# Delta rule's inversion: the transposed form of the inverse moves to the other half of the partitions

## The edit

XA stays with chunk c in half c of the partitions; XT, QQ, AV and a turned copy of kkh (kkF, made by DMA) now hold chunk c in half 1 - c. The products of a level follow: Q reads half c and writes half 1 - c; the two products with QQ read half 1 - c and write half c (for XA) and half 1 - c (for XT). A new product LT gives the transposed matrix in the other half, which XT's start was read from A4 before. ScalarE writes the unit matrix into XA and XT, and VectorE's operations on them touch only every second block of 2^level columns. The wait for the gates' store moves from VectorE to ScalarE, and the load of lnw and lnb waits for LT.

```diff
@@ -172,8 +172,8 @@
     ends = [[("mu", m), ("nm", m), ("yc", m), ("y2", m), ("vs", m), ("bv", m), ("sr", m), ("yn", m), ("yw", m),
              ("yb", m), ("yv", m), ("ob", m)] for m in range(MT)]
     for m in range(MT):
-        pe += [("A", m, j) for j in range(4)] + [("L", m), ("AV", m)]
-        act += [("AV", m, e) for e in range(2)]
+        pe += [("A", m, j) for j in range(4)] + [("L", m), ("LT", m), ("AV", m)]
+        act += [("eye", m, e) for e in range(2)] + [("AV", m, e) for e in range(2)]
         dve += [("A", m, j, e) for j in range(4) for e in range(2)]
         dve += [(name, m, k) for k in range(2) for name in ("x0", "xi")] + [(name, m, k) for k in range(2) for name in ("xt0", "xti")]
         for lv in range(1, LEVELS + 1):
@@ -365,6 +365,7 @@
         MM = at("mix", 44, "MM", [P, 2, R_PAIRS, R_HD])
         ST = at("gain", 0, "ST", [P, 2, R_PAIRS, R_HD])
         yy = [at("hid", 4, "yy0", [P, H1]), at("mix", 32, "yy1", [P, H1])]
+        kkF = [at("hid", 4, "kkF0", [P, H1]), at("mix", 32, "kkF1", [P, H1])]
         y2 = at("mix", 36, "y2", [P, H1])
         lnw = at("mix", 8, "lnw", [P, H1])
         lnb = at("mix", 12, "lnb", [P, H1])
@@ -460,6 +461,7 @@
         const_a = sem("const_a")
         const_b = sem("const_b")
         mask_step = sem("mask_step")
+        kk_in = sem("kk_in")
         lam_in = sem("lam_in")
         lam_step = sem("lam_step")
         lam_exp = sem("lam_exp")
@@ -912,7 +914,7 @@
                     bcast("rwkv_k_a_2", par[:], r_par_in)
                     pool.wait_ge(r_dve, RDVE["ka", m])
                     pool.dma_start(par[:], I["rwkv_r_k_2"].rearrange("o h n -> o (h n)").broadcast_to([P, H1])).then_inc(r_par_in, 16)
-                pool.wait_ge(r_pe, RPE["L", 0])
+                pool.wait_ge(r_pe, RPE["LT", 0])
                 bcast("rwkv_ln_w_2", lnw[:], r_ln_in)
                 bcast("rwkv_ln_b_2", lnb[:], r_ln_in)
 
@@ -1559,10 +1561,16 @@
                         last = nc.tensor.matmul(B[e][half[c], p * TC:(p + 1) * TC], kkrT[m][half[e], p, 0, half[c]],
                                                 bkT[m][half[e], p, 0, half[c]], start=True, stop=True)
                 RPE.mark(r_pe, last, "L", m)
+                wait(name_dve=("A", m, 1, 1))
+                for p in range(R_PAIRS):
+                    for e, c in quads:
+                        last = nc.tensor.matmul(B[2 + e][half[1 - c], p * TC:(p + 1) * TC], bkT[m][half[e], p, 0, half[c]],
+                                                kkrT[m][half[e], p, 0, half[c]], start=True, stop=True)
+                RPE.mark(r_pe, last, "LT", m)
                 wait(name_dve=("A", m, 3, 1))
                 for h in range(R_HEADS):
                     for c in range(2):
-                        last = nc.tensor.matmul(B[6 + h // 8][half[c], (h % 8) * TC:(h % 8 + 1) * TC], A4[h // 8][half[c], h % 8, 2],
+                        last = nc.tensor.matmul(B[6 + h // 8][half[1 - c], (h % 8) * TC:(h % 8 + 1) * TC], A4[h // 8][half[c], h % 8, 2],
                                                 vr[half[c], m, head(h)], start=True, stop=True)
                 RPE.mark(r_pe, last, "AV", m)
                 for lv in range(1, LEVELS + 1):
@@ -1571,7 +1579,7 @@
                         wait(name_dve=("X", m, lv - 1, k) if lv > 1 else ("xi", m, k))
                         for h in range(8 * k, 8 * k + 8):
                             for c in range(2):
-                                last = nc.tensor.matmul(B[k][half[c], (h % 8) * TC:(h % 8 + 1) * TC], A4[k][half[c], h % 8, 0],
+                                last = nc.tensor.matmul(B[k][half[1 - c], (h % 8) * TC:(h % 8 + 1) * TC], A4[k][half[c], h % 8, 0],
                                                         XA[half[c], h], start=True, stop=True)
                         RPE.mark(r_pe, last, "Q", m, lv, k)
                     for k in range(2):
@@ -1580,17 +1588,19 @@
                             cols = slice((h % 8) * TC, (h % 8 + 1) * TC)
                             if lv < LEVELS:
                                 for c in range(2):
-                                    nc.tensor.matmul(B[2 + k][half[c], cols], XT[half[c], h], QQ[half[c], h], start=True, stop=True)
+                                    nc.tensor.matmul(B[2 + k][half[c], cols], XT[half[1 - c], h], QQ[half[1 - c], h], start=True, stop=True)
                             for c in range(2):
-                                last = nc.tensor.matmul(B[4 + k][half[c], cols], QQ[half[c], h], XT[half[c], h], start=True, stop=True)
+                                last = nc.tensor.matmul(B[4 + k][half[1 - c], cols], QQ[half[1 - c], h], XT[half[1 - c], h],
+                                                        start=True, stop=True)
                         RPE.mark(r_pe, last, "XQ", m, lv, k)
                 wait(("AV", m, 1), ("XT", m, LEVELS, 1))
+                pe.wait_ge(kk_in, 32 * (m + 1))
                 for name, b0 in (("U", 0), ("W", 2)):
                     for h in heads:
                         for c in range(2):
-                            src = kkh[m][half[c], head(h)] if name == "U" else AV[half[c], h]
+                            src = kkF[m][half[1 - c], head(h)] if name == "U" else AV[half[1 - c], h]
                             last = nc.tensor.matmul(B[b0 + nat(h) // 8][half[c], (nat(h) % 8) * TC:(nat(h) % 8 + 1) * TC],
-                                                    XT[half[c], h], src, start=True, stop=True)
+                                                    XT[half[1 - c], h], src, start=True, stop=True)
                     RPE.mark(r_pe, last, name, m)
                 wait(("U", m, 1))
                 for p in range(R_PAIRS):
@@ -2333,10 +2343,25 @@
                 act.wait_ge(r_dve, RDVE["vs", m])
                 RACT.mark(r_act, nc.scalar.activation(rsm[:, 5], rsm[:, 4], ACT.Sqrt, bias=gn_eps, scale=1.0 / R_HD), "sd", m)
 
+            def half_turned(m):
+                for c in range(2):
+                    rows = [slice(TC * g, TC * g + TC) for g in (c, 1 - c)]
+                    act.dma_start(kkF[m][rows[0]], kkh[m][rows[1]]).then_inc(kk_in, 16)
+
+            act.wait_ge(r_pe, RPE["T", 1, 7])
+            half_turned(0)
             for m in range(MT):
+                if m == 0:
+                    for b in range(2):
+                        act.wait_ge(gate_out[b], 64)
+                for e, x in enumerate((XA, XT)):
+                    RACT.mark(r_act, nc.scalar.copy(x[:], eye64[:].unsqueeze(1).broadcast_to([P, R_HEADS, TC])), "eye", m, e)
                 act.wait_ge(r_pe, RPE["AV", m])
                 for e in range(2):
                     RACT.mark(r_act, nc.scalar.copy(AV[:, 8 * e:8 * e + 8].rearrange("p a s -> p (a s)"), B[6 + e]), "AV", m, e)
+                if m == 0:
+                    act.wait_ge(kk_in, 32)
+                    half_turned(1)
                 for name, dst, b0 in (("U", nU, 0), ("W", nW, 2)):
                     act.wait_ge(r_pe, RPE[name, m])
                     for q in range(2):
@@ -3117,6 +3142,7 @@
             wide = lambda t: t.unsqueeze(2).broadcast_to([P, R_HEADS, R_HD])
             over = lambda t: t.unsqueeze(1).broadcast_to([P, 8, TC])
             eight = lambda b: b.rearrange("p (a t) -> p a t", a=8)
+            blocks_of = lambda t, lv, e: t.rearrange("p h (n e w) -> p h n e w", e=2, w=1 << lv)[:, :, :, e]
             TT = nc.vector.tensor_tensor
 
             def step(ins, *name):
@@ -3282,19 +3308,19 @@
                                 mask2[:, :, 0:TC].unsqueeze(1).broadcast_to([P, 4, 2, TC]), ALU.mult), "A", m, j, e)
 
                 dve.wait_ge(r_pe, RPE["L", m])
-                if m == 0:
-                    for b in range(2):
-                        dve.wait_ge(gate_out[b], 64)
                 for k in range(2):
-                    h8 = slice(8 * k, 8 * k + 8)
-                    step(TT(XA[:, h8], eight(B[k]), over(level[:, 0, 0:TC]), ALU.mult), "x0", m, k)
+                    dve.wait_ge(r_act, RACT["eye", m, 0])
+                    x, l = blocks_of(XA[:, 8 * k:8 * k + 8], 0, 0), over(level[:, 0, 0:TC])
+                    step(TT(x, blocks_of(eight(B[k]), 0, 0), blocks_of(l, 0, 0), ALU.mult), "x0", m, k)
                     own("x0", m, k)
-                    step(TT(XA[:, h8], XA[:, h8], over(eye64[:]), ALU.add), "xi", m, k)
+                    step(TT(x, x, blocks_of(over(eye64[:]), 0, 0), ALU.add), "xi", m, k)
+                dve.wait_ge(r_pe, RPE["LT", m])
                 for k in range(2):
-                    h8 = slice(8 * k, 8 * k + 8)
-                    step(TT(XT[:, h8], A4[k][:, :, 0], over(level[:, 1, 0:TC]), ALU.mult), "xt0", m, k)
+                    dve.wait_ge(r_act, RACT["eye", m, 1])
+                    x, l = blocks_of(XT[:, 8 * k:8 * k + 8], 0, 1), over(level[:, 1, 0:TC])
+                    step(TT(x, blocks_of(eight(B[2 + k]), 0, 1), blocks_of(l, 0, 1), ALU.mult), "xt0", m, k)
                     own("xt0", m, k)
```

(8 more changed lines are left out.)

## What the kernel has to compute

```python
def step(S, inp):                       # one token; S is 64 x 64 for each of 16 heads
    r_t, w_t, k_t, v_t, kk_t, b_t = inp
    sa = jnp.einsum('bhvk,bhk->bhv', S, -kk_t)
    S = (S * w_t[:, :, None, :] + sa[..., None] * b_t[:, :, None, :]
         + v_t[..., None] * k_t[:, :, None, :])
    y = jnp.einsum('bhvk,bhk->bhv', S, r_t)
    return S, y
_, ys = lax.scan(step, S0, xs)          # over 256 tokens
```

## Baseline

| what | us |
| --- | --- |
| time, median of 3 runs | 3037.21 (3036.79 to 3040.31) |
| profiled execution: time; span | 3044.26; 3042.5 |
| PE busy in the span | 2973.4 (98%) |
| DVE busy; ACT busy | 1797.8 (59%); 1381.6 (45%) |
| granted TensorE clock, mean | 0.988 |
| delta rule, from its first matmul on the chain of waits to the first weight matmul after it | 2731.51 to 2845.96 |
| round m = 1, VectorE's four x0, xi and four xt0, xti | 2792.64 to 2797.95, 0.61 to 0.69 each |

### Profiler output for the unedited kernel

How to read it: one execution, slowest core, us unless ns; L and a number is a source line. 1 busy time by engine, 2 the same in 40 slices (tenths; PEclk the granted TensorE clock), 3 DMA queues, 4 the chain that set the end, 5 groups by cost and what they waited for, 6 DMA issues and landing times.

```text
span 3042.5 us, 46018 instructions
## 1 busy us (share of the span) xinstructions
PE 2973.4 (98%) x17935; PEld 2473.3 (81%) x17935; DVE 1797.8 (59%) x2046; ACT 1381.6 (45%) x1900; POOL 363.8 (12%) x421
## 2 busy tenths in 40 slices
PE   9999999999999997999999999999999999998899
PEld 7888788878888886888888888888888887878787
DVE  5555557655765666555555555556544666665765
ACT  5555444343443446444434444444544445550244
POOL 2000010980000766200000000000000000000000
PEclk9999999999999997999999999999999999999999
DMA  6555476765666886556656565655666667560264
GB/s 233 173 167 173 147 217 196 238 208 195 193 201 225 240 263 180 163 193 211 188 190 190 190 188 187 194 186 186 188 184 194 183 201 239 186 204 6 98 222 166
DMA packets 300807, 576.83 MB, mean 190 GB/s; under 512 B 21417, under 2 KB 40105, under 8 KB 298945
## 3 DMA queue, kind: packets, MB, share of 16 engines
q1 hardware_dynamic: 284400, 521.27, 54.1%
q0 software_dynamic: 10992, 43.07, 4.9%
q10 hardware_dynamic: 5218, 9.68, 0.9%
HBM read 546.18 MB, written 21.50 MB: 187 GB/s over the span
## 4 chain that ended last, share of the span: by engine, by line
PE 89%; POOL 5%; DVE 3%; ACT 2%; issue 1%; DMA 0%; ACTq 0%; DVEq 0%; POOLq 0%; SPq 0%
PE acc L961 26%; PE acc L968 25%; PE acc L962 25%; PE tp L976 2%; PE acc L1675 1%; PE acc L1682 1%; PE acc L1676 1%; POOL sb_t L756 1%; PE tp L1585 1%; POOL gA L758 1%; POOL gA L757 1%; PE acc L1583 1%; PE wk L1261 1%; DMA raw<-in_mlp_w_dram 0%; PE acc L1276 0%
## 5 line engine op out<-in xcount | busy, mean ns | idle before, releaser
L2418 DVE TENSOR_TENSOR wL<-raw,wH 128x1024 fp32r<-128x1024 f32 (+1 forms) x968 | 1201.9, 1250 | 1098.8 <-ACT wH L1740 1096.9
L1740 ACT CAST wH<-raw 128x1024 fp32r<-128x1024 f32 (+1 forms) x968 | 1009.5, 1046 | 1378.5 <-PE acc L968 1206.8
L961 PE MATMUL acc<-wH,xH 128*128 128x512 f32 (+1 forms) x2208 | 868.0, 394 | 0.1
L962 PE MATMUL acc<-wH,xL 128*128 128x512 f32 (+1 forms) x2208 | 857.0, 389 | 0.0
L968 PE MATMUL acc<-wL,xH 128*128 128x512 f32 (+1 forms) x2208 | 588.5, 388 | 5.8 <-DVE wL L2418 5.7
L961 PE MATMUL acc<-wH,hH 128*128 128x512 f32 x1472 | 576.3, 392 | 1.9 <-DVE hL L2473 1.9
L962 PE MATMUL acc<-wH,hL 128*128 128x512 f32 x1472 | 573.6, 390 | 0.0
L961 PEld LDWEIGHTS acc<-wH,xH 128*128 128x128 f32 x2208 | 416.0, 188 | 89.4 <-issue 3.8
L968 PEld LDWEIGHTS acc<-wL,xH 128*128 128x128 f32 x2208 | 413.4, 188 | 92.3 <-DVE wL L2418 6.7
L962 PEld LDWEIGHTS acc<-wH,xL 128*128 128x128 f32 x2208 | 416.2, 188 | 83.1 <-issue 0.5
L968 PE MATMUL acc<-wL,hH 128*128 128x512 f32 x1472 | 394.2, 390 | 0.0
(11 more groups left out here) (512 smaller groups left out, 2303.6 us busy)
## 6 DMA issues: line engine op xcount, KB each, us to landing
raw<-in_mlp_w_dram SPq DMA_DIRECT2D x512, 512.0 KB, 3.8
raw<-in_w_in_dram SPq DMA_DIRECT2D x192, 512.0 KB, 3.9
raw<-in_a_w_in_dram SPq DMA_DIRECT2D x96, 512.0 KB, 3.9
raw<-in_b_w_glu_dram SPq DMA_DIRECT2D x64, 512.0 KB, 3.5
raw<-in_a_w_out_dram SPq DMA_DIRECT2D x32, 512.0 KB, 3.7
raw<-in_w_out_dram SPq DMA_DIRECT2D x32, 512.0 KB, 4.3
raw<-in_w_proj_fox_dram SPq DMA_DIRECT2D x16, 512.0 KB, 5.6
raw<-in_w_proj_rwkv_dram SPq DMA_DIRECT2D x16, 512.0 KB, 4.8
```

Of the source, the lines that this page charges most:

```text
L961: nc.tensor.matmul(bank, aH[:, k, rows], wH[:, j % SPLIT, u, 0:n], start=k == 0, stop=False)
L962: nc.tensor.matmul(bank, aL[:, k, rows], wH[:, j % SPLIT, u, 0:n], start=False, stop=False)
L1740: nc.scalar.copy(wH[:, j % SPLIT, :, 0:n], raw[:, j % RAW, :, 0:n]).then_inc(high_done, 1)
L2418: nc.vector.tensor_tensor(wL[:, j % SPLIT, :, 0:n], raw[:, j % RAW, :, 0:n], wH[:, j % SPLIT, :, 0:n].bitcast(F32), ALU.subtract).then_inc ...
```

## On the chip

Change in run time: -0.15%.

The changed kernel takes 3033.25 us (median of 19 runs, 3029.27 to 3037.97) against 3037.32 us (19 runs): ratio 0.9985, 95% interval 0.9979 to 0.9991. It is faster, but by some 4 us and not by 18.5. The profiled execution of the kernel before is one of its longer ones, 7 us above its median, and that of the changed kernel 1 us above; so differences between the two profiles are larger than those of the medians.

What follows compares the result with a forecast made beforehand. TensorE and VectorE taking turns in the delta rule were taken as the bound, with Q ending last after the change; about 15 us (levels), 3 (entry) and 0.5 (last subtractions) make 18.5 us saved: 3018.5 us, range 3013 to 3026.

Steps and rivals of the forecast that it cites:

- products which use all four quarters run at 15 ns a matmul instruction: In each level, the two products with QQ use four quarters together: 1.9 to 2.1 us for their 128 instructions.
- Its 33 ns for products on two quarters: Before the change, products alternating between two quarters take 2.11 us for 64 instructions, 33 ns each.
- the levels' term of the sum: Delta rule's inversion: a level falls from 5.94 to about 4.0 us, 1.9 less; eight such levels save about 15 us.
- entry to the levels: Ahead of the levels, eight operations on half the columns save time; about 3 us net for both rounds.
- Q's two-quarter products would end last: In a level, VectorE's part falls to about 1.45 us, so Q's 2.0 us on TensorE end last.
- the forecast bound: In a level after the change, TensorE's Q, 2.0 us, outlasts VectorE's part; the level becomes about 4.0 us.
- VectorE's last subtractions: The last subtractions of the inversion, with halved columns, give 0.5 us.
- the rest would pass the gain on: After the delta rule: TensorE waits for this stage, so the 18.5 us should reach the kernel's end.
- The rival way to slower: TensorE stays at 0.21 us for 4 instructions throughout; level about 6.7 us, time about 3049 us; chance of slower 0.03.

## Looking back

### Why the prediction was wrong

The main cause of the measured outcome: in the levels (the doubling steps of the inversion, each with the product Q and then two products with QQ) the turns of TensorE and VectorE stopped being the limit, and the supply of TensorE's instructions became it: one block of 128 matmul instructions and 128 weight loads in about 3.6 us. A level has 192 matmul instructions, so it takes 5.4 us (21.66 us for four in the second round) where it took 5.94 before. With two heads merged in each matmul, that is with half the instructions for the same columns, the changed kernel took 3015.55 us and a level 3.63 us; the same merging left the kernel before at 3034.87 us and a level there at 5.70 us.

- The prediction said that products which use all four quarters run at 15 ns a matmul instruction, so that the 128 of a level's two products with QQ take about 1.9 us. The pace was right inside a block: in the second round the two products of the first level took 3.15 us (2793.19 to 2796.34) with a gap of 1.19 us in them, so 1.96 us without it. Its 33 ns for products on two quarters came from a time with the latency of the last one in it; by their starts they are 29.4 ns apart. That moved the forecast little.
- It then took that pace for a whole level of 192 instructions and got 4.0 us. This is the step that failed: the levels' term of the sum, 15 us, in which the supply of instructions stood at nothing. The 15 ns came from 60 matmul instructions in a row, less than a block. At that pace a block is used up in 1.9 us and the next comes after 3.6. Even a level's mean pace, with Q at 29 ns, would use up 128 of them in 2.5 us ((64 x 29 + 128 x 15) ns for 192). Each of the eight levels gained 0.5 us instead of the expected 1.9, so some 11 us in all did not come.
- The old pace hid this: 128 two-quarter matmul instructions at 29.4 ns take 3.76 us, just longer than a block's 3.6. Yet the profile before had the sign: two pauses of 1.20 and 1.07 us marked "issue", 128 matmul instructions apart, in the products behind M; the first stands in one that uses four quarters.
- It said that entry to the levels gains about 3 us over both rounds. Measured from the start of a round to the first product with QQ: 8.42 to 7.57 us, and 12.01 to 10.19, so 2.7 us. But a pause of 2.7 us then cuts the first of these products in the first round, and the new LT product adds 128 matmul instructions over the two rounds, a whole block. In that pause the next block's transfer began 3.6 us after TensorE had gone on, where it is 1.1 to 1.6 us in the second round, and from 2733 to 2738 the loads of lnw and lnb and the turned copy of kkh kept the DMA engines almost full (66.3% and 31.5% on their two queues). They may have held it back; no run took them away.
- Not in the prediction: the stretch between the two inversions became 1.3 us longer (18.51 to 19.84), as its pauses fell otherwise and add up to 3.2 us instead of 2.3; and the first inversion gained only 2.1 us against 5.6 in the second, of which 1.5 are a dip of the granted clock in the profile of the kernel before.
- It said that Q's two-quarter products would end last in place of VectorE. What ended last was neither, but the arrival of instructions: with VectorE's subtractions at full width again the two inversions took 68.9 us against 69.1. With two heads merged in each matmul the forecast bound, TensorE's own pace with Q in it, holds: no pause is left in a level of the second round, and VectorE is off the chain there.
- It gave 0.5 us to VectorE's last subtractions, and that came: from the last level's product to the start of U 0.83 and 0.84 us became 0.56 and 0.57 in the two rounds.
- That the rest would pass the gain on was right: from the end of the second inversion to the end of the span, 215.7 us became 215.0.
- The rival way to slower, TensorE at the pace of a low clock throughout, did not come; the granted clock over the two inversions was 0.95 and 1.00 where it had been 0.95 and 0.96.

What stays open: which part of the 3.6 us sets the block's time. By the records of the instruction queue's six packets in the levels of the second round, a block's transfer takes 1.0 to 1.4 us; it begins 1.1 to 1.6 us after TensorE goes on from a pause, and TensorE goes on 1.2 to 1.5 us after it ends. No run changed any of these.

### What to carry to other kernels

Before packing small matmuls into more of the array, count instructions: matmuls and weight loads of the stretch, against the best sustained rate that a trace shows over several hundred of them, not over one short product. Pauses marked "issue" at equal numbers of instructions are the sign that this limit is already touched. Where it binds, fewer and wider matmuls gain time (18 us here, in a run where each matmul did two heads with one head's weights); in a run with half the columns in each matmul a block did not become shorter (3.9 us).

### What the runs showed of the hardware

- Sustained over six blocks, TensorE got 128 matmul instructions with their weight loads in 3.6 us, 28 ns for each pair; within one block, products that use four quarters ran at 15 ns.
- On two quarters, 64-column fp32 matmul instructions ran at 29.4 ns and 128-column ones at 54 ns, but 32-column ones at 28.8 ns (1.84 us for 64), hardly faster than 64-column ones.
- In the run with half the columns in each matmul the granted clock fell to 1.2 GHz while TensorE stood in a pause of 4.1 us, and stayed there for 37.5 us; the kernel, with half of each level's products left out, came out no faster than the one before (3042.54 us, ratio 1.0010, 0.9999 to 1.0022).
